# Norms with raw tiles: who writes the two halves of the scaled residual

### Which function is being tuned?

```python
for layer in range(2):
    h = modulate(rms_norm(x, mix_norm[layer]), sh1, sc1)     # layer 1: "n1"
    x = x + g1 * mixer(h)                                    # "m0", "m1"
    h = modulate(rms_norm(x, ffn_norm[layer]), sh2, sc2)     # "f0", "f1"
    x = x + g2 * swiglu(h, w1, w2)                           # y of "f0", "f1"
...
h = rms_norm(x, norm1)                                       # "n2"
x = x + merged @ w_out                                       # "m2"
u = square(relu(rms_norm(x, norm2) @ w_up))                  # "f2"
x = x + u @ w_down

def rms_norm(x, w):
    return x * rsqrt(mean(x * x, -1) + 1e-6) * w
def modulate(h, shift, scale):
    return h * (1 + scale) + shift
```

### What was edited?

ACT writes the upper raw half itself: xres times weight, rounded, into SBUF, ahead of the square where the chunks come one by one (f0, f1, f2). DVE makes the lower half from xres, the weight and the upper half in one scalar_tensor_tensor, (xres * weight) - upper. The cast and its link go, and so does the PSUM bank between the engines with its wait (`x_raw`). ACT waits for the residual (`x_chunk`) before the copy now, and, in the held norms, for the release of the last tile's first unit.

```diff
+        def ffn_raw(k):
+            return raw_hi[:, k, :], raw_lo[:, k, :]
+        def late_raw(k):
+            return late_hi[:, k, :], late_lo[:, k, :]
+        def x_both(k):
+            return x_hi[:, k, :], x_lo[:, k, :]
...
-            def scale(st, k, weight):
-                n = NORMS[st] - 1
+            def scale(st, k, weight, raw):
                 if k == 0:
-                    act.wait_ge(sem("coef_ready"), n + 1)
-                else:
-                    act.wait_ge(sem("x_raw"), KC * n + max(k - 1, 0))
-                f(ps[:, TEMP[k % 2], :], xres[:, k, :], ACT.Copy, scale=weight[:, k:k + 1]).then_inc(sem("x_scaled"), 1)
+                    act.wait_ge(sem("coef_ready"), NORMS[st])
+                f(raw(k)[0], xres[:, k, :], ACT.Copy, scale=weight[:, k:k + 1]).then_inc(sem("x_scaled"), 1)
...
             for k in range(KC):
+                x_chunk(act, "m0", k)
+                scale("f0", k, coef, ffn_raw)
                 square("f0", "m0", k)
-                scale("f0", k, coef)
...
                 if st == "n1":
                     was_drained(act, "late2")
+                act.wait_ge(emptied[last_tile[y] % RING], last_tile[y] // RING + 1)
                 for k in range(KC - 1):
-                    scale(st, k, weight)
+                    scale(st, k, weight, late_raw)
                 square(st, y, KC - 1)
-                scale(st, KC - 1, weight)
+                scale(st, KC - 1, weight, late_raw)
...
-            def raw_split(st, k, hi, lo):
+            def raw_split(st, k, hi, lo, weight):
                 dve.wait_ge(sem("x_scaled"), KC * (NORMS[st] - 1) + k + 1)
-                t = ps[:, TEMP[k % 2], :]
-                link(dve.tensor_copy(hi, t))
-                tt(lo, t, hi.bitcast(F32), ALU.subtract).then_inc(sem("x_raw"), 1)
+                stt(lo, xres[:, k, :], weight[:, k:k + 1], hi.bitcast(F32), ALU.mult, ALU.subtract).then_inc(sem("x_raw"), 1)
```

More of the change, by code:

```diff
@@ L1769, in _ @@
             for k in range(KC):
+                x_chunk(act, "m1", k)
+                scale("f1", k, coef, ffn_raw)
                 square("f1", "m1", k)
-                scale("f1", k, coef)
             root("f1")
@@ L1941, in _ @@
             for k in range(KC):
+                x_chunk(act, "m2", k)
+                scale("f2", k, V("norm2", 0, KC), x_both)
                 square("f2", "m2", k)
-                scale("f2", k, V("norm2", 0, KC))
             b = ready(act, ("f2", "ss"))
@@ L2023, in M @@
                 return mod[:, a:a + n]
-            def x_both(k):
-                return x_hi[:, k, :], x_lo[:, k, :]
             def split(v, st, k):
@@ L2062, in sum_square, with residual @@
                 ins.then_inc(sem("x_summed"), 1)
-            def residual(y, st, layer=None, part=0, raw=None, held=None, rs2=False, last=False):
+            def residual(y, st, layer=None, part=0, raw=None, weight=coef, held=None, rs2=False, last=False):
                 for k in range(KC):
@@ L2077, in residual @@
                         for n in range(KC - 1):
-                            raw_split(st, n, *raw(n))
+                            raw_split(st, n, *raw(n), weight)
                     name = (y, "y", k % 4)
@@ L2091, in residual @@
                     if raw is not None and (held is None or k == KC - 1):
-                        raw_split(st, k, *raw(k))
+                        raw_split(st, k, *raw(k), weight)
                     if k < KC - 1:
@@ L2515, in _ @@
             make_coef(V("ffn_norm", 0, KC), 0, 3)
-            residual("m0", "f0", 0, 2, raw=lambda k: (raw_hi[:, k, :], raw_lo[:, k, :]))
+            residual("m0", "f0", 0, 2, raw=ffn_raw)
             ffn("f0")
@@ L2522, in _ @@
             make_coef(V("mix_norm", KC, KC), 1, 0)
-            residual("f0", "n1", 0, 5, raw=lambda k: (late_hi[:, k, :], late_lo[:, k, :]), held=last_tile["f0"], last=True)
+            residual("f0", "n1", 0, 5, raw=late_raw, held=last_tile["f0"], last=True)
             x_chunk(dve, "f0", KC - 1)
@@ L2619, in _ @@
             make_coef(V("ffn_norm", KC, KC), 1, 3)
-            residual("m1", "f1", 1, 2, raw=lambda k: (raw_hi[:, k, :], raw_lo[:, k, :]))
+            residual("m1", "f1", 1, 2, raw=ffn_raw)
             ffn("f1")
@@ L2633, in _ @@
             dve.memset(small[:, 10:11], 0.0).then_inc(sem("coef_ready"), 1)
-            residual("f1", "n2", 1, 5, raw=lambda k: (late_hi[:, k, :], late_lo[:, k, :]), held=last_tile["f1"])
+            residual("f1", "n2", 1, 5, raw=late_raw, weight=V("norm1", 0, KC), held=last_tile["f1"])
             for g in range(2):
@@ L2825, in _ @@
             dve.memset(small[:, 10:11], 0.0).then_inc(sem("coef_ready"), 1)
-            residual("m2", "f2", raw=x_both)
+            residual("m2", "f2", raw=x_both, weight=V("norm2", 0, KC))
             for half in range(2):
```

### Where does the old version spend its time?

One profiled execution on the slowest core, in us unless ns is written; L12 is line 12 of the kernel. 1 busy time (PEld: TensorE's weight loads), 2 busy tenths in 40 slices (PEclk: granted clock), 3 DMA queues, 4 the chain that ended last, 5 costly groups with the idle time before them and its releaser, 6 DMA issues.

```text
span 2538.6 us, 32331 instructions
## 1 busy us (share of the span) xinstructions
PE 2479.7 (98%) x11607; PEld 1981.7 (78%) x11607; DVE 1040.7 (41%) x1893; ACT 450.4 (18%) x891; POOL 1832.6 (72%) x1567
## 2 busy tenths in 40 slices
PE   6999999999999999999999999999999999999998
PEld 3667778888887778888888768788888888888886
DVE  5898656444347454111050123105664134331322
ACT  3213520000012520000011111113443101100000
POOL 4564367787987368888988755786554988888885
PEclk9999999999999999999999999999999999999999
DMA  6323225555532122222333212222112222222232
GB/s 259 125 75 133 75 100 181 183 190 170 190 101 75 46 75 91 99 93 98 108 133 112 83 58 67 78 96 67 59 51 98 93 94 96 91 99 93 98 99 83
DMA packets 73367, 267.52 MB, mean 105 GB/s; under 512 B 8240, under 2 KB 9024, under 8 KB 72768
## 3 DMA queue, kind: packets, MB, share of 16 engines
q1 hardware_dynamic: 60288, 215.97, 25.3%
q10 hardware_dynamic: 12992, 50.34, 5.8%
HBM read 262.08 MB, written 4.19 MB: 105 GB/s over the span
## 4 chain that ended last, share of the span: by engine, by line
PE 87%; DVE 5%; issue 3%; POOL 2%; ACT 1%; DMA 1%; ACTq 0%; DVEq 0%; POOLq 0%; SPq 0%
PE ps L414 24%; PE ps L415 24%; PE ps L416 24%; PE ps L645 2%; PE ps L646 2%; PE ps L647 2%; PE ps L1146 1%; POOL lowers L1972 1%; POOL uppers L1969 1%; PE ps L1202 1%; PE ps L666 1%; PE ps L1227 1%; PE ps L1116 1%; DMA xres<-in_x 1%; PE ps L458 1%
## 5 line engine op out<-in xcount | busy, mean ns | idle before, releaser
L1969 POOL TENSOR_TENSOR uppers<-ring,ones 128x512 fp32r<-128x512 f32 x778 | 821.5, 1056 | 596.5 <-DMA ring<-in_stream 592.6
L1972 POOL TENSOR_TENSOR lowers<-ring,uppers 128x512 fp32r<-128x512 f32 x778 | 1021.5, 1313 | 61.0
L414 PE MATMUL ps<-x_hi,uppers 128*128 128x512 f32 x1120 | 451.0, 403 | 0.0
L416 PE MATMUL ps<-x_hi,lowers 128*128 128x512 f32 x1120 | 436.9, 390 | 0.0
L415 PE MATMUL ps<-x_lo,uppers 128*128 128x512 f32 x1120 | 436.6, 390 | 0.0
L414 PE MATMUL ps<-h_hi,uppers 128*128 128x264 f32 (+1 forms) x832 | 286.4, 344 | 4.1 <-DVE od_lo L2782 3.5
L414 PE MATMUL ps<-hid,uppers 128*128 128x512 f32 x736 | 289.1, 393 | 0.0
L416 PE MATMUL ps<-hid,lowers 128*128 128x512 f32 x736 | 286.8, 390 | 0.0
L415 PE MATMUL ps<-hid,uppers 128*128 128x512 f32 x736 | 286.6, 389 | 0.0
L415 PE MATMUL ps<-h_lo,uppers 128*128 128x264 f32 (+1 forms) x832 | 280.3, 337 | 0.0
L416 PE MATMUL ps<-h_hi,lowers 128*128 128x264 f32 (+1 forms) x832 | 279.5, 336 | 0.0
(11 more groups left out here) (367 smaller groups left out, 3173.2 us busy)
## 6 DMA issues: line engine op xcount, KB each, us to landing
ring<-in_stream SPq DMA_DIRECT2D x389, 512.0 KB, 3.2
sq<-in_ada_late ACTq DMA_DIRECT2D x20, 512.0 KB, 3.2
rs<-in_ada_late ACTq DMA_DIRECT2D x20, 512.0 KB, 4.7
big<-in_ada_late ACTq DMA_DIRECT2D x16, 512.0 KB, 4.5
big<-in_stream SPq DMA_DIRECT2D x13, 512.0 KB, 16.0
gate<-in_ada_rest ACTq DMA_DIRECT2D x12, 512.0 KB, 3.2
big<-in_ada_rest ACTq DMA_DIRECT2D x12, 512.0 KB, 3.7
hbuf<-in_stream SPq DMA_DIRECT2D x4, 512.0 KB, 6.7
```

What stands on the lines that cost most here:

```text
L414: pe.matmul(out, upper, hi, start=start, stop=False)
L416: return pe.matmul(out, lower, hi, start=False, stop=stop)
L1969: pool.tensor_tensor(uppers[:, s, at], w[:, at], ones[:, 0:1].broadcast_to((P, UNIT // 2)), ALU.mult)\
L1972: pool.tensor_tensor(lowers[:, s, at], w[:, at], uppers[:, s, at].bitcast(F32), ALU.subtract)\
```

### How long did it take before?

| | before |
|---|---|
| three runs, us | 2537.59, 2539.02, 2539.91 |
| median, us | 2539.02 |
| profiled execution, span, us (its only time on the page) | 2538.6 |
| PE busy | 2479.7 us, 98% |
| POOL busy | 1832.6 us, 72% |
| DVE busy | 1040.7 us, 41% |
| ACT busy | 450.4 us, 18% |
| PE's share of the chain that ended last | 87% |

### What happened to the run time?

Run time stayed within half a per cent, up by 0.35%.

The changed kernel takes **2546.43 us** (median of 5 runs, 2541.01 to 2550.23), the kernel before, run beside it, 2537.59 us (2535.06 to 2539.91): ratio 1.0035, 95% interval 1.0024 to 1.0045. That is 8.8 us slower, more than the 0.2% from which on the prediction called a kernel slower, and 1.6 us under the 2548.0 forecast. The profiled execution took 2550.23 us, the longest of its five, so the parts of the span read from it show the top of the loss.

A forecast was written before the change was run, and what follows sets the result against it. PE, busy 98%, bounds the kernel and waits for POOL at shift_rows. POOL delay of 7.3 us plus 1.7 us of low clock gives 9.0 us on 2538.6, 2547.6, plus 0.4 for the median: 2548.0 us; range 2541.0 to 2552.7.

The forecast's parts named there:

- Six stts at 0.375: Norm f0: six of eight stts each delay POOL by 0.375 us on average, reaching PE at shift_rows.
- Six stts less a lead of 0.2: Held norm n1: six stts at 0.375 us delay POOL, less POOL's lead of some 0.2 us over PE.
- The low clock: PE after new stalls in f0 and n1: one of two brings a 1.2 GHz stretch, 1.7 us (bounds 0 and 3.4).
- eight at 0.375: Norm f1: all eight stts fall before POOL delivers what PE awaits, each delaying POOL by 0.375 us.
- near 7 us: PE's wait at shift_rows in f1, for POOL's L1972, was to grow from 4.0 us to this.
- n2 and f2: Cost 0 there: POOL is ahead in n2, where shift_rows is missing, and pauses 0.75 us per unit's DMA in f2.
- The casts: Removing 40 DVE casts (L2048), 0.69 us each, gains 0, since PE waits for DVE in none of the five norms.
- Faster, 2533.3: Rival: f1's shift_rows wait is for DVE's last sum, so the shorter chain saves 5.7 us; chance 0.04.
- It is wrong if the stt takes 0.75 us beside a busy POOL: Sign against the forecast, which expected the new stt at 1.3 to 1.7 us except where POOL is idle.
- row of L2798: Existing stt with two SBUF inputs, 1.41 us beside POOL uppers of 1.49 and lowers of 1.59; basis of the price.
- A whole instruction lost per stt: Rival: POOL stands 0.74 us for each of 20 stts, 14.6 us, total about 2555; chance 0.04.
- The sum: Whole kernel: 7.3 us of POOL delay reaching PE plus 1.7 us of low clock, 9.0 us slower.

The follow-up runs named there:

- f0 alone: The change made at norm f0 only, the other four norms as in the kernel before: 2539.28 us against 2537.97, ratio 1.0006.
- n1 alone: The change made at held norm n1 only, the other four norms as in the kernel before: 2541.67 us against 2537.97, ratio 1.0012.
- one-input kernel: Kernel before plus one extra DVE stt per raw half, reading PSUM and SBUF, its result overwritten: 2548.01 us, ratio 1.0044.

### Why was the prediction right?

**The mechanism** stands. The stt contends with POOL, POOL's delay reaches PE at shift_rows, and nothing else of the change costs anything that could be measured: with the second SBUF input away, all else kept, the time is that of before.

**The count and the price, f0.** Six stts at 0.375, 2.25 us on POOL. POOL's way in f0 from its start to the operation that shift_rows needs is 335.42 to 366.27, 30.85 us, against 28.45 before: +2.40. PE lost as much: from f0's first residual to its first shift row it takes 34.39 us, against 32.09. Right. But the prediction put all of it at shift_rows, and it read the list of PE's waits as having one entry for these norms. The list before has a second, the first y tiles of f0 (2.33 us) and f1 (1.25 us):

```profile
PE ps L414 <- POOL lowers L1972: 3.6, 2, 2.3
```

In f0 that wait grew to 3.08 us, with the longer stretch at the low clock behind it, worth some 1.7 us. It cost nothing more, because PE would have stood for POOL at shift_rows anyway: 0.43 us were left there of the 2.12 us that f0 alone shows. With f0 alone the low stretch was as short as before, PE stood those 2.12 us, and a low stretch followed them (0.83 over 363 to 373, 1.7 us of work): 4.1 us. Why the same stall of 3.08 us is followed by a short stretch in one profile and by a long one in three others stays open.

**n1** was mis-sized. Six stts less a lead of 0.2, 2.05 us, was the term. It was seven operations of POOL, 2.6 us, and there was no lead: PE's wait is 3.00 us (2.86 with n1 alone). What was off is the place of POOL against PE and DVE, taken from the one trace before. There POOL's last run of operations ahead of n1, which starts when a weight unit lands (DMA), begins 14.80 us before PE is done with its tile; in the changed kernel 14.03 us, with n1 alone 14.22, and with f0 alone, n1's code unchanged, 14.02. Some 0.6 to 0.8 us later, POOL has no lead, and one more of its operations lies beside the splits. That this comes from the change is not shown. The low clock was counted once and came here, at 1.65 us for the 1.7 of the sum, so n1 cost PE about 4.7 us for the 3.75 counted.

**f1**: eight at 0.375, 3.0 us. POOL lost 3.37; PE lost 2.67 at shift_rows and 0.3 at the first y tile, 3.0 together. Right, and "near 7 us" was 6.66.

**n2 and f2** at 0: +0.8 us in the trace, for the last residual behind seven long stts, and 0.55 us (ratio 1.0001) in the runs. The stts there do take 1.47 us in the mean in n2 and 1.66 in f2, beside a POOL that has pauses. A long instruction costs nothing where PE waits neither for it nor for POOL.

**The casts** at 0: right, with DVE's lead now measured at 1.4 us in f1. "Faster, 2533.3" assumed that PE's wait in f1 was for DVE's last sum. The one-input kernel shows what that looks like: PE starts 0.2 us behind the sum, and the wait grows with DVE's chain. In the kernel before it doesn't hang on it: the form without the second SBUF input has no cast either, and still waits 4.0 us.

**A sign that failed**: "It is wrong if the stt takes 0.75 us beside a busy POOL." In f1 it does, the median there is 0.75 us, and the forecast was right all the same. The two losses are not tied: in nearly all pairs the one that starts second pays. The row of L2798 shows the case in which both pay; in f1 ScalarE's handover makes five of the eight stts start just ahead of POOL's lower, and POOL pays 0.30 to 0.46 us alone. The start in the trace decides it only roughly: the stt of 362.13 started 0.04 us ahead of POOL's lower and took 1.1 us longer itself, while the same pair in the second profile of the changed kernel (362.85 and 362.91) left the stt at 0.75 us and made the lower 1.85. The average of 0.375 was near: POOL lost 8.4 us over 21 operations in f0, n1 and f1, 0.40 each. Four of f1's lowers, counted at 0.30, lose 0.43 to 0.46.

**"A whole instruction lost per stt"** (2555) is out: the most that an operation of POOL lost in f0, n1 or f1 is 0.55 us (an upper of 1.59 in f1) of the stt's 0.75. What it loses, in f0 and f1, is what is left of the stt's run when POOL's operation starts, less 0.13 to 0.18 us. The stt of 919.17 ends at 919.92, 0.60 us after POOL's start at 919.32, and POOL lost 0.46; the upper of 937.01 had 0.68 us left to wait for and lost 0.55. The Trainium skill (SBUF — State Buffer, "Summary: rules for kernel authors") says that the second to issue blocks until the first is through; read as the rest of the first's run, not as a full instruction more, the trace nearly agrees, with that 0.13 to 0.18 us less. The Trainium skill (SBUF — State Buffer, "Who interferes with whom") says that a DVE instruction with at most one SBUF input, outside DVE's two-port modes, does not contend. The trace agrees: 40 more stts with one SBUF input left POOL at 1055 and 1311 ns.

**The sum**: 9.0 us, and 8.8 and 7.8 were measured. The agreement owes something to luck: n1 and n2 cost more in the trace than was counted, some 1.0 and 0.8 us, and the medians of the runs show less than the one profiled execution.

### What carries over to other kernels?

Before you save an operation on an engine with slack, count the SBUF inputs of what replaces it. In this kernel a DVE instruction with two of them cost a POOL that reads SBUF without a pause some 0.3 to 0.55 us, and as POOL feeds the engine that bounds the kernel, that was the price; with one input in PSUM it was gone. Move only the operation that waits: with both pairs of shift rows late, the pair on which nobody had waited brought a new wait on two other engines and took back all that was won. And look for the lead of the next in line (DVE's sum was ready only 1.4 us ahead of POOL) before you call an engine idle; a lead read from one trace can be gone in the next, as n1's 0.2 us was.

### What did the runs show of the hardware?

An operation's own duration doesn't tell whether it contends: 0.75 us for most stts in f1, as if undisturbed, and up to 0.46 us lost on the lower beside them. When both engines run back to back, as in n1, they lose alike: 1.48 us for an stt of 0.75, 1.49 and 1.61 for POOL's 1.04 and 1.29. The pitch of a POOL upper there (its run and the gap to the next), 1.56 us, is less than 1.04 + 0.75, so parts of the two operations do still run side by side.
